# A bidirectional Mamba scan whose chunk loop is reordered across chunks

### What is the reference?

```
a_cs = jnp.cumsum(a, axis=-1)
decay_in = jnp.exp(segsum(a))
cb = jnp.einsum('bclgn,bcsgn->bgcls', cq, bq)
y_diag = jnp.einsum('bgcls,bgrcls,bcsgrp->bclgrp', cb, decay_in, x)
decay_st = jnp.exp(a_cs[..., -1:] - a_cs)
states = jnp.einsum('bcsgn,bgrcs,bcsgrp->bcgrpn', bq, decay_st, x)
...
y_off = jnp.einsum('bclgn,bcgrpn,bgrcl->bclgrp', cq, prev, jnp.exp(a_cs))
```

```
y = y_f + y_b + skip.reshape(b, s, SSM_INNER)
gated = (y * jax.nn.silu(z.astype(jnp.float32))).reshape(b, s, g, SSM_INNER // g)
out = rmsnorm(gated, norm_w.reshape(g, SSM_INNER // g))
```

### What was edited?

- Two buffers each for `Eb`, `Hfb`, `y1` and `gst`.
- A chunk's normalisation (`dve_norm`), transposes and copy (`act_ssm`, split from `act_finish`) run within the next chunk.
- The state of chunk ci+1 is computed at the end of chunk ci; `dve_h` opens DVE's chunk.
- `Yf`, `Yb`, segments, exp and the weights of chunks 0 and 1 are placed in the backward pass, at its steps 8 to 13.
- POOL's share of `Wm`, `xdt` and the addition in `dve_y` go to DVE, in wider operations: two for `cbm`, one for `xdt`, two for `Wm`. POOL keeps `Yb` and the rotations' sums.
- Mean and epsilon are folded into Ln's scale and bias.
- `qh` and `qr` are first in the query list, and `qhs` is stored there.

```
-    ent += [("qh", 0, 0), ("rot", 7, 0), ("qr", 0, 0)]
+        ent += ([("qh", 0, 0), ("q", 0, 1), ("qr", 0, 0)] if g == 0 else [("q", g, 1), ("rot", 4 + g - 1, 0)]) + [("q", g, 2), ("q", g, 3), ("q", g, 0)]
+    ent += [("rot", 7, 0)]
...
     def pe_state(n, ci):
         if n > 0:
             pe.wait_ge(st_h.s, st_h.at(n - 1))
-        if n > 15:
-            pe.wait_ge(ssm_ev.s, ssm_ev.at(n - 16))
+        if n > 16:
+            pe.wait_ge(ssm_ev.s, ssm_ev.at(n - 17))
...
     def pe_out(ci):
...
         if ci > 0:
-            pe.wait_ge(y_g.s, y_g.at(ci - 1))
+            pe.wait_ge(ysum.s, ysum.at(ci - 1))
...
     def pe_prog():
...
             pe_state(k, ci)
+            if k == 10:
+                pe_seg(0, 0); pe_cb(0); pe_seg(0, 1)
+            if k == 13:
+                pe_seg(1, 0)
+                pe_cb(1)
+                pe_seg(1, 1)
...
-        for ci in range(2):
-            pe_seg(ci, 0); pe_cb(ci); pe_seg(ci, 1)
+        pe_state(15, 0)
+        pe.wait_ge(hbb_ok.s, hbb_ok.at(15))
         for ci in range(16):
             pe_out(ci)
...
             pe_z(ci + 1)
-            pe_state(15 + ci, ci)
             if ci + 2 < 16:
                 pe_seg(ci + 2, 1)
-            pe_tr(ci)
+            if ci > 0:
+                pe_tr(ci - 1)
+            if ci + 1 < 16:
+                pe_state(16 + ci, ci + 1)
...
     def act_prog():
...
         for ci in range(16):
-            if ci > 0:
-                act_hfb(ci)
+            for e in fsteps[ci][:1]:
+                act_ent(e)
             if ci + 2 < 16:
                 act_exp(ci + 2, 0)
-            for e in fsteps[ci][:1]:
-                act_ent(e)
             act_z(ci + 1)
+            act_hfb(ci + 1)
             if ci + 2 < 16:
                 act_exp(ci + 2, 1)
+            if ci > 0:
+                act_ssm(ci - 1)
             act_finish(ci)
...
     def dve_w(ci):
...
+        for d, mask in enumerate((c.TU, c.TL)):
+            dve.tensor_tensor(out=cbm[:, :, d, :], in0=pb[2][:, 0:256].rearrange("p (g l) -> p g l", l=128), in1=mask.unsqueeze(1).to_broadcast([128, 2, 128]),
+                              op=ALU.mult).then_inc(cbm_ok.s, 1)
...
         for g in range(2):
-            dve.tensor_tensor(out=Wm[:, 0, g * 4:(g + 1) * 4, :], in0=Eb[:, g * 4:(g + 1) * 4, :], in1=cbm[:, g, 0, :].unsqueeze(1).to_broadcast([128, 4, 128]),
-                              op=ALU.mult)._wait_ge(eb_ok.s, eb_ok.at(2 * ci + g)).then_inc(wmf.s, 1)
-        dve.tensor_tensor(out=x3(xdt[:, 0, :]), in0=x3(x_tok[:, ci, :]), in1=bc3(dtw[:, 0, ci, :], 8, 64), op=ALU.mult).then_inc(xdf.s, 1)
+            dve.wait_ge(eb_ok.s, eb_ok.at(2 * ci + g))
+            dve.tensor_tensor(out=Wm[:, :, g * 4:(g + 1) * 4, :], in0=Ebs[ci % 2][:, g * 4:(g + 1) * 4, :].unsqueeze(1).to_broadcast([128, 2, 4, 128]),
+                              in1=cbm[:, g, :, :].unsqueeze(2).to_broadcast([128, 2, 4, 128]), op=ALU.mult).then_inc(wm.s, 1)
...
     def dve_prog():
...
         for ci in range(16):
+            dve_h(15 + ci, 0, ci, Hf)
             if ci + 2 < 16:
                 dve_yf(ci + 2)
-            dve_xw(15 + ci, 0, ci)
             if ci + 1 < 16:
                 dve_w(ci + 1)
+                dve_xw(16 + ci, 0, ci + 1)
             for e in fsteps[ci][:1]:
                 dve_ent(e)
+            if ci > 0:
+                dve_norm(ci - 1)
             dve_y(ci)
-            dve_h(15 + ci, 0, ci, Hf)
-            dve_norm(ci)
```

More of the change, by code:

```diff
@@ L884, in ssd @@
     Yf = m.sb("Yf", [128, 8, 128], F32); Yb = m.sb("Yb", [128, 8, 128], F32)
-    Eb = m.sb("Eb", [128, 8, 128], BF16)
+    Ebs = [m.sb(f"Eb{i}", [128, 8, 128], BF16) for i in range(2)]
     cbm = m.sb("cbm", [128, 2, 2, 128], BF16)
@@ L1075, in sp_ent @@
             return
+        if kind == "qr":
+            sp.wait_ge(qh_ok.s, qh_ok.at(1))
+            for i in range(4):
+                sp.dma_start(out=c.qh_d.rearrange("(s i r) o -> s i r o", s=8, i=4, r=16)[:, i, :, :], in_=qhst[:, i:i + 1]).then_inc(qhout.s, 16)
         if e not in st_n:
@@ L1164, in pe_out @@
         for g in range(2):
-            ins = pe.matmul(pb[4][:, g * 256:(g + 1) * 256], lhsT=CT[:, g, cs], rhs=Hfb[:, g * 256:(g + 1) * 256], start=True, stop=True)
+            ins = pe.matmul(pb[4][:, g * 256:(g + 1) * 256], lhsT=CT[:, g, cs], rhs=Hfbs[ci % 2][:, g * 256:(g + 1) * 256], start=True, stop=True)
         ins.then_inc(yo_mm.s, 1)
@@ L1207, in pe_prog @@
         for g in range(2):
-            pe.matmul(pb[4][0:1, g * 256:(g + 1) * 256], lhsT=c.CTh[:, g:g + 1], rhs=Hfb[:, g * 256:(g + 1) * 256], start=True, stop=True)
+            pe.matmul(pb[4][0:1, g * 256:(g + 1) * 256], lhsT=c.CTh[:, g:g + 1], rhs=Hfbs[0][:, g * 256:(g + 1) * 256], start=True, stop=True)
         for g in range(2):
@@ L1218, in act_exp @@
     def act_exp(ci, hg):
[L1219 to L1222, removed]
+        if hg == 0 and ci > 1:
+            act.wait_ge(wm.s, wm.at(2 * ci - 3))
+        act.activation(out=Ebs[ci % 2][:, hg * 4:(hg + 1) * 4, :], in_=pb[0][:, :].rearrange("p (h l) -> p h l", l=128), func=AF.Exp)._wait_ge(
             seg_mm.s, seg_mm.at(2 * ci + hg)).then_inc(eb_ok.s, 1)
@@ L1226, in act_hfb @@
         act.wait_ge(hf_z.s, hf_z.at(0))
+        if ci > 1:
+            act.wait_ge(yo_mm.s, yo_mm.at(2 * ci - 4))
         if ci > 0:
-            act.wait_ge(yo_mm.s, yo_mm.at(2 * ci - 2))
             act.wait_ge(st_h.s, st_h.at(14 + ci))
-        act.activation(out=Hfb[:], in_=Hf[:], func=AF.Copy).then_inc(hfb_ok.s, 1)
+        act.activation(out=Hfbs[ci % 2][:], in_=Hf[:], func=AF.Copy).then_inc(hfb_ok.s, 1)
     def act_finish(ci):
+        r = slice(0, 128) if ci < 16 else slice(0, 1)
+        y1 = y1s[ci % 2]; gst = gsts[ci % 2]
+        if ci >= 2:
+            act.wait_ge(stok_ok.s, stok_ok.at(2 * ci - 3))
         for g in range(2):
@@ L1266, in act_prog @@
                 act_ent(e)
[L1267 to L1273 removed]
+        act_ssm(15)
+        act_finish(16)
         act.wait_ge(ssz.s, ssz.at(0))
```

129 lines of the change are left out of this document (57 added, 72 removed).

### What does the profiler show before the change?

The page is one execution under the profiler, slowest core; times in us unless marked ns, Lnnn a source line. Parts: engine busy times, 40 slices in busy tenths (PEclk is TensorE's granted clock), DMA queues, the critical chain, the costliest instruction groups (busy, mean ns, idle before and its releaser), DMA issues.

```text
span 1953.6 us, 26714 instructions; the slowest of 8 cores (1934.5 to 1953.6 us)
## 1 busy us (share of the span) xinstructions
PE 1711.3 (88%) x9747; PEld 749.9 (38%) x9747; DVE 976.8 (50%) x1327; ACT 1049.3 (54%) x1413; POOL 242.9 (12%) x243
## 2 busy tenths in 40 slices
PE   5998898876666619999999999998899999999998
PEld 2665554333333302223222222223474444444443
DVE  2234577457786711463555442344654554455544
ACT  1345676334444418886888888883334442144421
POOL 0100010034344300000000000000002331022200
PEclk8999999987888759998999999998999999999999
DMA  9864171230000056122111000003718995367712
GB/s 265 174 190 124 17 93 23 78 68 11 20 19 22 6 97 205 44 65 66 44 44 44 1 1 1 1 1 82 230 71 118 111 112 87 116 84 78 77 62 92
DMA packets 180510, 148.75 MB, mean 76 GB/s; under 512 B 112417, under 2 KB 160161, under 8 KB 179874
## 3 DMA queue, kind: packets, MB, share of 16 engines
q0 software_dynamic: 118608, 40.92, 19.4%
q1 hardware_dynamic: 59698, 104.03, 16.9%
q10 hardware_dynamic: 2080, 2.10, 0.4%
HBM read 160.14 MB, written 27.79 MB: 96 GB/s over the span
## 4 chain that ended last, share of the span: by engine, by line
PE 72%; DVE 10%; DMA 5%; issue 5%; ACT 4%; SPq 1%; POOL 1%; DVEq 0%; ACTq 0%; POOLq 0%
PE ps L1574 13%; PE ps L1996 8%; PE ps L1548 7%; PE ps L1977 7%; PE ps L1985 7%; PE ps L151 4%; PE ps L1580 4%; PE ps L440 4%; PE ps L1767 3%; PE ps L993 3%; DVE adas L1631 2%; PE ps L418 1%; PE ps L402 1%; DMA vA<-vs 1%; DMA qhs<-qhst 1%
## 5 line engine op out<-in xcount | busy, mean ns | idle before, releaser
L1614 ACT ACTIVATE PT<-ps 128x1024 bf16<-128x1024 f32 x512 | 501.6, 1022 | 121.8 <-PE ps L1548 103.4
L1574 PE MATMUL ps<-PT,vA 128*128 128x512 bf16 x1024 | 314.7, 387 | 13.8 <-DMA vA<-vs 7.2
L1548 PE MATMUL ps<-qT,kT 64*128 64x512 bf16 x1024 | 201.5, 391 | 21.3 <-DMA kT<-kTs 20.4
L1977 PE MATMUL ps<-h2T,wgb 128*128 128x512 bf16 (+1 forms) x880 | 163.3, 336 | 2.1 <-DVEq L65 1.2
L1985 PE MATMUL ps<-h2T,wub 128*128 128x512 bf16 x704 | 161.9, 384 | 3.7 <-DMA wub<-w_ffn_in 3.7
L1996 PE MATMUL ps<-wfob,actT 128*128 128x512 bf16 x704 | 156.6, 386 | 7.5 <-DVE actT L2047 7.5
L1548 PEld LDWEIGHTS ps<-qT,kT 64*128 64x128 bf16 x1024 | 49.2, 93 | 201.7 <-issue 201.5
L1574 PEld LDWEIGHTS ps<-PT,vA 128*128 128x128 bf16 x1024 | 59.4, 97 | 134.9 <-issue 134.9
L1977 PEld LDWEIGHTS ps<-h2T,wgb 128*128 128x128 bf16 x880 | 76.2, 97 | 91.1 <-issue 4.2
L2017 ACT ACTIVATE facc<-facc 128x1024 f32<-128x1024 f32 x44 | 46.5, 1057 | 116.5 <-DVE facc L2036 116.5
L1996 PEld LDWEIGHTS ps<-wfob,actT 128*128 128x128 bf16 x704 | 69.8, 99 | 94.3 <-issue 14.2
(11 more groups left out here) (341 smaller groups left out, 2675.7 us busy)
## 6 DMA issues: line engine op xcount, KB each, us to landing
xt<-x SPq DMA_DIRECT2D x48, 512.0 KB, 5.9
wab<-w_ada SPq DMA_DIRECT2D x22, 1024.0 KB, 16.6
wgb<-w_ffn_in POOLq DMA_DIRECT2D x44, 256.0 KB, 4.8
wub<-w_ffn_in POOLq DMA_DIRECT2D x44, 256.0 KB, 5.7
x1s<-x1t SPq DMA_DIRECT2D x16, 512.0 KB, 6.7
xr<-x1s SPq DMA_DIRECT2D x16, 512.0 KB, 3.3
out<-ot SPq DMA_DIRECT2D x16, 512.0 KB
wfob<-w_ffn_out POOLq DMA_DIRECT2D x22, 256.0 KB, 7.0
```

Source lines behind the costliest of these rows:

```text
L1548: ins = pe.matmul(pb[2 * (n % 2) + sub][:, :], lhsT=kT[prt, h, kt * 128:(kt + 1) * 128], rhs=qT[prt, h, qg * 512:(qg + 1) * 512], start=Tr ...
L1574: pe.matmul(bank(sub, u)[:, :], lhsT=vA[:, kt, h * 128:(h + 1) * 128], rhs=PT[i % NPT][:, sub * 512:(sub + 1) * 512], start=kt == 0, stop= ...
L1614: act.activation(out=PT[i % NPT][:], in_=ps[:, b:b + 1024], func=AF.Exp, scale=0.125)._wait_ge(sc_ok.s, sc_ok.at(n)).then_inc(pt_ok.s, 1)
L1977: ins = pe.matmul(pb[k % 2][:, 0:r1 - r0], lhsT=wgb[wj][:, kc, :], rhs=h2T[:, kc, t0 - 1 + r0:t0 - 1 + r1], start=kc == 0, stop=kc == 7)
```

### How long did it take before?

| what | value |
|---|---|
| median of 3 runs | 1948.89 us (1947.37 to 2112.31) |
| profiled execution | 1954.65 us |
| its span, first to last instruction, slowest core (3) | 1953.6 us |
| spans of the 8 cores | 1934.5 to 1953.6 us |
| busy over the span: PE, DVE, ACT, POOL | 1711.3, 976.8, 1049.3, 242.9 us |
| mean granted TensorE clock, core 3 | 0.934 |

### What happened to the run time?

Run time went down by 3.4%.

The changed kernel takes 1886.5 us (median of 4 runs) against 1952.78 us of the kernel before on the same chip (median of 4): a ratio of 0.966, 95% interval 0.9624 to 0.9697. It is faster by 3.4%, and the forecast of 1881 us is 5.5 us too low.

A forecast was written before the change was run, and what follows sets the result against it. The loop was taken as bound by the latency of one chunk's end. Gains of 54.1 + 9.5 + 1.5 + 3 = 68.1 us off 1954.65 gave 1886.6 profiled, 1881 as median; 8 in 10 range 1854 to 1912.

The forecast's parts named there:

- The bound before: Old chunk loop: bound by the latency of one chunk's end; PE waits 78.3 us for `stok` before the transposes.
- The swollen operations: Loop: POOL's simultaneous operations lengthen DVE's; `Wm` 1.34 us in the mean, wide `Wm` forecast at 0.70.
- The block: Loop: POOL's remaining `Yb` blocks DVE for 1.4 us per chunk, bounds 0 and 2.1.
- eleven chunks at DVE's 12.8: Loop: DVE's queue, 11.4 us of operations plus 1.4 of blocking, sets the pace of eleven chunks.
- the ring through ACT: Loop: PE, ACT, PE with the state behind the `ssmT` copy, 12.3 us per chunk, just under DVE's 12.8.
- `pe_out`'s 1.9 us: Loop: PE's share of the 12.3 us per chunk starts with `pe_out`; `Yf`, 2.0 us after the state, hides beside it.
- The long chunks: Loop: chunks 0, 2, 10 and 13, where a second projection follows the state, take 1.74 us more, 14.0.
- The clock rival: Loop: lower PE clock; at 0.7 the kernel takes 1912 us, chance 0.05; at 1.2 GHz 1993, chance 0.03.
- Before the loop: Preparing chunks 0 and 1 in the backward pass: first `pe_out` at 420, gain 9.5 us, bounds 4 and 20.
- PE's wait for the query weights: Loop start: weights land near 425, PE asks at about 424; counted as nothing, at most 4 us.
- Behind the loop: After the last chunk: 1.5 us from the shorter end, 3 of up to 4.2 from storing `qhs` early.
- The 1.2 us: Attention's loads: part of the early store's 4.2 us not counted, as `w_out` loads start together with q, k and v.

The follow-up runs named there:

- experiment 1: Changed kernel with normalisation, transposes and copy of a chunk's end issued in their own chunk again: 1950.1 to 1952.7 us, ratio to the kernel before 0.9999.
- experiment 2: Changed kernel with POOL's share (half of `Wm` and `xdt`, the addition) back on POOL in narrow operations: 1909.2 and 1909.5 us, ratio 0.978.
- experiment 6: Changed kernel with `Yb` on DVE behind `Yf`, leaving POOL only the rotations' sums: 1892.6 to 1894.8 us, ratio 0.9718.
- experiment 4: Changed kernel with the transposes in bank 2's free half, so the state does not wait for `ssmT`: 1884.8 to 1888.6 us, ratio 0.9677.
- experiment 8: Changed kernel with `Yf` issued ahead of Hf on DVE: 1876.7 to 1881.8 us, ratio on record 0.9674.
- experiment 9: Changed kernel with `Yf` ahead of Hf on DVE and `Hfb` ahead of silu on ACT: 1879.4 to 1881.2 us, ratio 0.9628.
- experiment 11: Changed kernel with transposes in bank 2, `Yf` ahead of Hf and `Hfb` ahead of silu together: 1866.0 and 1866.2 us, ratio 0.9561.
- experiment 3: Changed kernel with the preparation of chunks 0 and 1 put back behind the backward pass: 1892.2 to 1894.1 us, ratio 0.9697.
- experiment 5: Changed kernel with the extra query projected last again and its store at the end: 1887.7 to 1904.0 us, ratio 0.9711.

### Why was the prediction right, and where it was not?

The sum forecast 68.1 us by the profiled execution; 70.1 were won (1954.65 to 1884.58). The terms, from the rows of both kernels:

| term | forecast | measured |
|---|---|---|
| first `pe_out` earlier | 9.5 | 429.61 - 421.42 = 8.2 |
| loop, chunk 0 to 15 | 54.1 | 250.6 - 203.3 = 47.3 |
| last `pe_out` to the first load | 4.5 | 26.4 - 22.2 = 4.2 |
| that load to the first product of P and V | 0 | 24.9 - 21.2 = 3.7 |
| from there to the end | 0 | 1223.2 - 1216.5 = 6.7 |

So the total is partly luck: the loop fell short by 6.8 us, and 10.4 came from behind it unforeseen. The profiled cores are not special in this: in the mean of the eight cores the first `pe_out` comes 9.0 us earlier (427.2 to 418.2) and the loop is 48.2 us shorter (249.7 to 201.5).

*The bound before.* Right: the wait for `stok` goes, and experiment 1, which brings it back, loses everything, though a part of that by the states' order.

*The swollen operations.* `Wm` was taken at 0.70 and measured 0.68, and the sign of POOL's blocks is shown by experiments 2 and 6. Hf, a product of two SBUF operands, is stretched beside `Yb` (1.251 us) and is not without it (0.688); products that read PSUM stay near 0.68 in both. The block was mis-sized: 0.9 us a chunk and not 1.4. The exclusive lock of which the Trainium skill speaks ("SBUF — State Buffer", "SBUF: two separate sides") agrees with these runs.

*The step that failed* is "eleven chunks at DVE's 12.8". DVE is busy for 11.2 us per chunk, blocks included. Besides the smaller block, the sum took each row at its whole duration, while rows of independent operations overlap: y's two products start 0.60 us apart and last 0.68. The groups of DVE add up to 181 us, their union is 168.4, so 0.9 a chunk was counted twice. The pace is set by the ring through ACT, forecast at 12.3 and shown at 12.48 in the chain. It was called second; it is first. That the two numbers agree so well is in part chance, as the forecast has `pe_out`'s 1.9 us where the chain has the 2.07 us from Hf to the segment, through `Yf`. The ring also has two branches, through `Yf` and through `ssmT`, where the forecast hid `Yf` beside `pe_out`. Experiments 4, 8, 9 and 11 open them one by one: either alone brings 0 to 5 us, both 18. The loop says the same in the mean of the eight cores: 201.5 us in the changed kernel, 203.7 with `ssmT` opened alone, 194.3 with `Yf` and `Hfb` first, 183.6 with all three.

*The long chunks.* The list named 0, 2, 10 and 13 for 1.74 more. Chunk 0 took 11.8 us, the others 19.4 (15.4 in core 3), 15.8 and 15.4, but 4, 8, 9 and 11 were 13.4 to 17.7 too. The rows name two causes that the forecast lacked: in 9 and 11 the granted clock was 0.83 and 0.78, where it was 1.00 in chunks 3 to 6, and DVE stands for 11.9 us in four chunks before the rotation's product, as the evicted query comes late. By these rows they carry a ring of 12.5 to a mean of 13.55; no run takes them away one by one. The clock rival was thus real in single chunks, while the loop as a whole went the other way, from 0.82 to 0.93. What starts a low stretch in one chunk and not in another was not settled.

*Before the loop.* Right, 421.4 for 420, and experiment 3 puts the price of undoing it at 6.4 us there and 8.7 in all. PE's wait for the query weights does not show in the profiled core.

*Behind the loop.* The store left the chain as forecast. It was priced at 4.2 us less 1.2, because POOL's loads of `w_out` would then start together with q, k and v, and the shorter chunk's end at 1.5. By experiment 5 the store is worth 3.2 us up to the first load, and 1.0 is left for the chunk's end. The 1.2 us were to be lost behind that load; there V lands 2.5 us sooner than before, not later. The order of issue does not explain it, as the other cores of the kernel before show (experiment 5); the cause stays open.

*The rest* cannot be told from chance: from attention's first product of P and V to the end, which no edit touches, the profiled executions of all the kernels here took 1211.0 to 1223.2 us, and that of before is the longest.

### What carries over to other kernels?

When a chain of latency is taken off the path, look for every ring that closes within one turn of the loop, and write down its branches: two of about the same length hide each other, so opening one shows little until the other is open too. Sum an engine's queue by the distance of its starts where operations overlap, not by the durations of its rows. Read a difference on all cores before naming its cause: one core's rows made the order of two DMA issues look like the reason for a faster load, and the other cores spoke against it. Pipelining has to move the consumers' order with it: the states one chunk ahead without the late end were slower per chunk than the old loop.

### What did the runs show of the hardware?

- One VectorE product of 1024 bf16 elements per partition with a repeated operand took 0.68 us, and one of half that width 0.93 to 1.34 in the mean where GpSimd ran its own half beside it (0.43 once, ahead of GpSimd's).
- A 512-element product of two SBUF operands took 0.688 us in the mean with no `Yb` on GpSimd and 1.251 with it; single ones reach 2.38.
- Ln with a tile as bias took 0.30 us, and 0.21 without one in the kernel before; the exp behind it, without one, took 0.20 in both.
- The first 1024 KB of V took 17.5 to 20.9 us to land on the eight cores of the changed kernel and 22.6 to 27.0 before. Loads of `w_out` issued beside it did not make it faster: within the kernel before it took longer with them beside (24.8 to 27.0) than 2.9 to 4.4 us ahead (22.6 to 22.8).
